# Thirteen column pairs by Strassen in the input projection, and four filler tiles per attention head

## The chip, the cores and the metric

One core of one Trainium2 chip runs the whole kernel; the other cores are idle. The core has five engines that run side by side and meet through semaphores: TensorE (PE in the profile; PEld is its weight load), VectorE (DVE), ScalarE (ACT), GpSimd (POOL) and SyncE (SP). SP and POOL also issue the DMA transfers. The metric is the device time of one execution in microseconds, the median of three runs.

## The reference

One decoder layer over 512 prompt tokens and 64 sample tokens, 576 columns in all, everything in float32. What matters here is its first half:

```python
z = rmsnorm(x, g) @ w_in                       # (576, 2048) @ (2048, 7168): 56 tiles of 128 columns
rq, rk, rv, rg, dq, dk, dv = split(z)          # 8 tiles each
rq, rk = rotary(rq), rotary(rk)                # all 128 rows of a tile are turned
dq, dk = rotary(dq, 32 rows), rotary(dk, 32 rows)
ret  = retention_chunkwise(rq, rk, rv)         # 8 heads, gated by silu(rg)
diff = softmax(q1 k1) v - lam * softmax(q2 k2) v   # 4 heads; the samples also read paged keys and values
x = x + rmsnorm(concat(ret, diff) @ w_out, g2)
```

Cross-attention and a squared-ReLU MLP follow; the change does not touch them.

## The kernel before

**Products.** Each float32 operand is kept as a high and a low part (`w_hi`, `w_lo`, `act_hi`, `act_lo`), and a product is three matmuls: high by high, high by low, low by high. A tile of 128 output columns has 16 chunks of the inner dimension, three matmuls and two halves of 288 columns: 96 matmuls of 128 by 288. For each stripe of weights SP loads `w_raw` (two buffers), ACT makes `w_hi` (L1182, or L1266 for a quarter of a pair) and DVE makes `w_lo` (L1801, L1968).

**The 56 tiles of the input projection** are made in three ways.

1. `ZE` = 6 tiles plainly, at the start.
2. `IN_PAIRS` = 9 pairs of tiles by Strassen: a pair is a 2 by 2 block product in 7 products of 24 matmuls (`product`, L3019 to L3021), 168 matmuls in place of 192. In each pair DVE and ACT form the sums of weight blocks (L2016, L2020, L2035, L2038), split them, join the products (L1974) and scale them (L1979). The first `IN_TURNED` = 5 pairs are tiles of dq and dk, and each of their two tiles is also turned by DVE (`i_turn`, four operations, L1992 to L1998). DVE does the turn of pair k - 1 within its pass over pair k. On SP, `in_store(p - 2, f)` waits for that turn and stands in front of the loads of pair p, `in_load(p, 0, 0)` last.
3. The other 32 tiles (`ZR`, the retention's four groups, numbered r) are **filler**. Their matmuls are put between the small steps of the attention heads, so that PE has work while DVE and ACT do a softmax. The four differential heads take `HT` = 6 tiles each and the first four retention heads two each.

**A differential head** is written out by hand as one fixed order per engine. On PE it is: fill; transposes of keys and values; fill; and for each of four query blocks qb two score matmuls, a fill, a wait for DVE's `norm`, and transposes of the result (`at`). Then come the outputs, the samples' key pages (`page_keys`, `page_scores`), and the value pages (`page_values`, L3158), with a fill between every two steps. `fill(...)` is counted in quarters of a tile (24 matmuls, L2909); the four query blocks have 2, 3, 3 and 3 quarters. DVE runs the softmax chain of a query block (mask, maximum, bias, reciprocals, `norm`) and, behind `norm`, a `tile_end(j)`: it empties the finished filler tile (`z_ret`: seven operations where r % 4 is 0 or 1, because those tiles are turned; two operations, `z_take`, otherwise) and splits the next weights (`split`, one `lo` of 128 by 2048). Only then does it copy `at` and begin on the next query block. `d_low`, a subtraction for the head before, stands behind the last `norm`.

**Pages.** The samples' keys and values lie in pages. A head needs eight key pages and eight value pages (two DMAs each), through four buffers. POOL loads value pages 4 and 5 when `page_values(0)` has released their buffers, 6 and 7 when `page_values(1)` has; then it issues `d_load(h + 1)`, the next head's `d_z`. The 16 page numbers are read into POOL registers by `value_load` (L983), ahead of the head loop. As POOL's code is written, those reads stand behind `pool.wait_ge(v_m, 7 * IN_PAIRS - 4)`, near the end of the last pair, and in front of nothing but the heads' own transfers; the first of these is `d_load(0)`.

Of the kernel before, what the change touches and what calls it, by code (L numbers as in the profile page):

```python
# [21 lines left out]
P = 128  # L22
# [11 lines left out]
RH = 8  # L34
# [16 lines left out]
HT = 6  # L51
# [7 lines left out]
IN_PAIRS = 9  # L59
IN_TURNED = 5  # L60
# [123 lines left out]
d_fill = [(2, 3), (4, 5, 6), (7, 8, 9), (10, 11, 12)]  # L184


def program(nc, x_prompt, x_sample, mem_prompt, state_ret, cache_k, cache_v, cache_mk, cache_mv, pages,
# [5 lines left out]
    with ctx:  # L193
# [458 lines left out]
        IN0 = 16 * ALL_PAIRS  # L652
        UIN0 = DH * 2 * 16 * NPG
# [31 lines left out]
        def _(sp):  # L685
# [29 lines left out]
            def in_load(p, f, k):  # L715

                dst, done = ((r11, v_in[1]), (r12, v_in[2]), (r21, v_in[3]), (r22, v_in[0]))[2 * f + k]
                col = (ZR + ZE + 2 * p + f) * P
                sp.dma_start(dst.rearrange("p (k n) -> p k n", k=KH),
                             in_v[:, KH * k:KH * (k + 1), col:col + P]).then_inc(done, 16)  # L720

            def in_store(p, f):

                if p < 0:
                    return
                if p < IN_TURNED:
                    sp.wait_ge(v_s, 2 * IN_TURNED + 2 * p + f + 1)
                else:
                    sp.wait_ge(v_c, 6 * (p + 1) + 2 + 3 * f)
                sp.dma_start(z_d[ZE + 2 * p + f], z_out[f][:]).then_inc(s_zst[f], 16)  # L730
# [22 lines left out]
            def fill_load(r):  # L753
                col = r % 4 * RH + r // 4
                return in_v[:, :, col * P:(col + 1) * P]
# [10 lines left out]
            for r in range(2, ZR):  # L766
                sp.wait_ge(s_wlo, S_IN + ZE + r - 1)
                w_load(sp, None, r % 2, fill_load(r), KC)
                if r >= 3:
                    z_store(ZE + r - 3, ZD + r - 3, (r - 3) % 2)  # L770
# [140 lines left out]
        def _(pool):  # L911
# [33 lines left out]
            pool.wait_ge(v_s, 4 * IN_TURNED)  # L945
            pool.dma_start(in_hold[1], hold_v[1]).then_inc(i_held, 16)
            for b in range(2):
                pool.wait_ge(s_zst[b], 16 * 9)
# [16 lines left out]
            def r_load_z(h):  # L965

                for b in range(2):
                    pool.wait_ge(s_zst[b], 16 * (ZD // 2 + 2 * h + 2))
# [203 lines left out]
        def _(act):  # L1172
# [102 lines left out]
            def i_act(k):  # L1275
# [3 lines left out]
                if first:  # L1279
                    act.sem_inc(v_e, 2)  # L1280
                    act.sem_inc(v_s, 2 * IN_TURNED)
# [42 lines left out]
            for h in range(DH):  # L1324
# [12 lines left out]
                for s in range(8):  # L1337
                    qb, m = s // 2, s % 2
                    act.wait_ge(D_DVE.sem, D_DVE.of(f"bias{s}", h))
                    if s >= 2:  # L1340
                        act.wait_ge(D_PE.sem, D_PE.of(f"at{2 * qb - 1}", h))
                    K = P * (qb + 1)
                    act.wait_ge(D_ACT.sem, D_ACT.before(f"exp{s}", h))
                    D_ACT.did(nc.scalar.activation(d_p[m][:, 0:K], A[m][:, 0:K], ACT.Exp, bias=d_bias[:, s:s + 1], scale=SCALE,
                                                   accum_out=d_sum[:, s:s + 1]), f"exp{s}")
                    if s == 1 and h:
                        d_high(h - 1)
                    if s in (3, 5, 7):
                        split((s - 1) // 2)
                for p in range(DB // 2):  # L1350
                    act.wait_ge(D_PE.sem, D_PE.of(f"kt{p}", h))
                    if p:
                        act.wait_ge(D_PE.sem, D_PE.of(f"st{p - 1}", h))
                    act.wait_ge(D_ACT.sem, D_ACT.before(f"kt{p}", h))
                    for g in range(2):
                        ins = nc.scalar.activation(d_kt[g][:].rearrange("p g d -> p (g d)"), A[2 + g][:], ACT.Copy)
                    D_ACT.did(ins, f"kt{p}")
                    if p == 2:
                        split(4)
# [8 lines left out]
                split(5)  # L1368
# [422 lines left out]
        def _(dve):  # L1791
# [189 lines left out]
            def i_turn(k, f, made):  # L1981

                if k >= IN_TURNED:
                    return
                n = 2 * k + f
                z = z_out[f][0:32, :].rearrange("p (a t) -> p a t", a=2)
                if n == 0:
                    dve.wait_ge(i_held, 48)
                else:
                    dve.wait_ge(v_s, 2 * IN_TURNED + n)  # L1990
# [96 lines left out]
            def d_head(h):  # L2087
# [5 lines left out]
                def tile_end(j):  # L2093

                    r = h * HT + j - 1
                    z_ret(ZE + r, r % 2, 16 * ((ZD + r) // 2), r % 4, r // 4 * 2 + r % 4)
# [9 lines left out]
                for qb in range(PC):  # L2106
# [35 lines left out]
                tile_end(3)  # L2142
# [4 lines left out]
                tile_end(4)  # L2147
# [28 lines left out]
                tile_end(5)  # L2176
# [7 lines left out]
                tile_end(6)  # L2184
# [23 lines left out]
            def r_head(h):  # L2208
                z, tab, s0 = r_zin[h % 2], r_tab[h % 2], r_s0[h % 2]
                first = ZE + 4 * HT + 2 * h  # L2210
                stored = 16 * ((ZD + 4 * HT + 2 * h) // 2)
                turns = (first - ZE) // 4 * 2
                part = (first - ZE) % 4
# [63 lines left out]
                if h < RF - 1:  # L2277
                    z_ret(first, 0, stored, part, turns + part)
# [12 lines left out]
                if h == RF - 1:  # L2291
                    z_ret(first, 0, stored, part, turns + part)
# [11 lines left out]
                if h < RF:  # L2304
# [3 lines left out]
                    z_ret(first + 1, 1, stored, part + 1, turns + part + 1)  # L2308
# [590 lines left out]
        def _(pe):  # L2899
# [168 lines left out]
            with pe.Fori(0, DH) as h:  # L3068
                def fill(*quarters):
                    for q in quarters:  # L3070
                        for part in range(2):
                            fill_half(q, part)

                def fill_half(q, part):
                    j, part = q // 4, 2 * (q % 4) + part
# [12 lines left out]
                fill(0)  # L3088
# [12 lines left out]
                fill(1)  # L3101
                for s in range(8):
# [7 lines left out]
                    if m:  # L3110
                        fill(*d_fill[qb])
# [8 lines left out]
                fill(13)  # L3120
# [43 lines left out]
                fill(14)  # L3164
# [3 lines left out]
                fill(15)  # L3168
                page_keys(2)
                page_scores(1)  # L3170
                fill(16)
                page_keys(3)
                page_scores(2)
                fill(17)
# [4 lines left out]
                fill(18)  # L3179
# [4 lines left out]
                fill(19)  # L3184
# [15 lines left out]
                fill_half(23, 1)  # L3200
# [511 lines left out]
```

## Time and profile before

| | us |
|---|---|
| median of three runs | 2866.84 (2866.24 to 2868.13) |
| the profiled execution | 2870.36 |
| its span, first to last instruction | 2868.7 |
| PE busy in it | 2789.5 (97%) |
| DVE busy | 2087.2 (73%) |
| ACT busy | 1097.8 (38%) |
| mean granted TensorE clock | 0.988 of 2.4 GHz |

The page gives busy times per engine, the chain of work that ended last, and the costliest groups of instructions. Because PE is busy almost throughout, the useful views are those that show where it is not: the waits of PE, the chain in order of time, and the busy times of single stretches. The pairs run from 161 us to 374 us, the four differential heads from 375 us to 786 us, and the retention heads from there to some 1060 us.

### The profile page before, as it was taken

The numbers are of one execution on the slowest core, as the hardware profiler recorded it, in microseconds if no ns is written. First come the engines' busy times: TensorE is split into PE (matmuls) and PEld (weight loads), VectorE is DVE, ScalarE is ACT, GpSimd is POOL, SyncE is SP. The second block draws the span as 40 slices with busy tenths as digits, with TensorE's granted clock in tenths as the row PEclk, the third lists the DMA queues.
The fourth block names the chain that finished last, engine by engine and source line by source line (L and its number), as shares of the span: only waits on it lengthen the run. The fifth ranks groups of instructions, "written<-read, shape, count | busy, mean of one in ns | idle before, by whom it ended". The sixth has DMA issues, their size and how long they took to land.

```text
span 2868.7 us, 48373 instructions
## 1 busy us (share of the span) xinstructions
PE 2789.5 (97%) x18690; PEld 2562.7 (89%) x18690; DVE 2087.2 (73%) x2655; ACT 1097.8 (38%) x1376; POOL 276.5 (10%) x444
## 2 busy tenths in 40 slices
PE   7999999999999999999999999999989999999998
PEld 7899998999899999778899999999978888888887
DVE  6799854555466654746887777777778888888886
ACT  6333333223233323443544444444443333333332
POOL 0000013112222100000000000000010000000000
PEclk9999999999999999999999999999999999999999
DMA  6443465455567645252254444444453534444353
GB/s 219 152 115 115 124 190 176 142 167 167 182 207 232 208 163 166 65 156 74 104 162 145 144 139 149 141 148 145 134 192 126 163 100 141 153 134 150 99 178 132
DMA packets 387828, 430.36 MB, mean 150 GB/s; under 512 B 13750, under 2 KB 300716, under 8 KB 385516
## 3 DMA queue, kind: packets, MB, share of 16 engines
q1 hardware_dynamic: 345960, 269.19, 31.4%
q0 software_dynamic: 41504, 159.26, 16.0%
q8 instruction: 90, 1.47, 0.2%
q14 instruction: 46, 0.38, 0.0%
q10 hardware_dynamic: 228, 0.06, 0.0%
HBM read 342.21 MB, written 86.25 MB: 149 GB/s over the span
## 4 chain that ended last, share of the span: by engine, by line
PE 82%; DVE 8%; issue 5%; DMA 2%; ACT 1%; POOL 1%; POOLq 0%; DVEq 0%; SPq 0%; ACTq 0%
PE gemm L2909 23%; PE aux L3019 4%; PE gemm L3019 4%; PE aux L3021 4%; PE aux L3020 4%; PE gemm L3021 4%; PE gemm L3020 4%; PE gemm L3600 3%; PE gemm L3601 3%; PE gemm L3602 3%; PE aux L3600 3%; PE aux L3602 3%; PE aux L3601 3%; PE aux L3065 1%; PE gemm L2995 1%
## 5 line engine op out<-in xcount | busy, mean ns | idle before, releaser
L2909 PE MATMUL gemm<-act_hi,w_hi 128*128 128x288 f32 x1968 | 441.2, 306 | 4.2 <-DVE act_lo L2383 2.8
L2909 PE MATMUL gemm<-act_hi,w_lo 128*128 128x288 f32 x1968 | 422.2, 296 | 0.0
L2909 PE MATMUL gemm<-act_lo,w_hi 128*128 128x288 f32 x1968 | 421.9, 296 | 0.0
L2909 PEld LDWEIGHTS gemm<-act_hi,w_hi 128*128 128x128 f32 x1968 | 315.3, 189 | 34.7 <-issue 23.7
L2909 PEld LDWEIGHTS gemm<-act_hi,w_lo 128*128 128x128 f32 x1968 | 317.8, 189 | 0.0
L2909 PEld LDWEIGHTS gemm<-act_lo,w_hi 128*128 128x128 f32 x1968 | 317.7, 189 | 0.0
L1691 ACT ACTIVATE w_hi<-w_raw 128x2048 fp32r<-128x2048 f32 x60 | 115.1, 1919 | 308.4 <-PE aux L3602 178.1
L2555 DVE TENSOR_TENSOR w_lo<-w_raw,w_hi 128x1024 fp32r<-128x1024 f32 x120 | 146.6, 1222 | 108.5 <-ACT w_hi L1614 108.5
L1801 DVE TENSOR_TENSOR w_lo<-w_raw,w_hi 128x2048 fp32r<-128x2048 f32 x71 | 162.4, 2288 | 57.0 <-ACT w_hi L1182 56.4
L1182 ACT ACTIVATE w_hi<-w_raw 128x2048 fp32r<-128x2048 f32 x71 | 136.0, 1916 | 123.5 <-PE gemm L2909 64.7
L2649 DVE TENSOR_TENSOR w_lo<-w_raw,w_hi 128x2048 fp32r<-128x2048 f32 x60 | 137.3, 2289 | 24.0 <-ACT w_hi L1691 23.0
L1614 ACT ACTIVATE w_hi<-w_raw 128x1024 fp32r<-128x1024 f32 x120 | 126.1, 1052 | 51.1 <-PE gemm L3021 26.5
L3019 PE MATMUL aux<-act_hi,w_hi 128*128 128x288 f32 x480 | 141.3, 294 | 0.0
L3020 PE MATMUL aux<-act_lo,w_hi 128*128 128x288 f32 x480 | 141.2, 294 | 0.0
L3021 PE MATMUL aux<-act_hi,w_lo 128*128 128x288 f32 x480 | 141.2, 294 | 0.0
L3019 PE MATMUL gemm<-act_hi,w_hi 128*128 128x288 f32 x456 | 135.0, 296 | 2.6 <-DVE w_lo L2555 2.6
L3020 PE MATMUL gemm<-act_lo,w_hi 128*128 128x288 f32 x456 | 134.8, 296 | 0.0
L3021 PE MATMUL gemm<-act_hi,w_lo 128*128 128x288 f32 x456 | 134.8, 296 | 0.0
L2555 DVE TENSOR_TENSOR w_lo<-side_hi,w_hi 128x1024 fp32r<-128x1024 f32 x90 | 110.1, 1224 | 26.5 <-ACT w_hi L1614 26.4
L1691 ACT ACTIVATE w_hi<-side_hi 128x2048 fp32r<-128x2048 f32 x45 | 86.4, 1919 | 106.6 <-PE gemm L3602 54.6
L3019 PE MATMUL aux<-y_op,w_hi 128*128 128x288 f32 x320 | 97.3, 304 | 12.1 <-ACT side_lo L1620 5.4
L1614 ACT ACTIVATE w_hi<-side_hi 128x1024 fp32r<-128x1024 f32 x90 | 95.0, 1055 | 34.1 <-DVE side_hi L2609 33.7
(525 smaller groups left out, 7407.3 us busy)
## 6 DMA issues: line engine op xcount, KB each, us to landing
w_raw<-in_w_mlp_up SPq DMA_DIRECT2D x120, 512.0 KB, 4.2
w_raw<-in_w_in SPq DMA_DIRECT2D x37, 1024.0 KB, 5.8
w_raw<-in_w_mlp_down SPq DMA_DIRECT2D x32, 1024.0 KB, 6.3
side_hi<-in_w_mlp_down SPq DMA_DIRECT2D x32, 1024.0 KB, 7.2
w_raw<-in_w_in SPq DMA_DIRECT2D x38, 512.0 KB, 4.2
w_raw<-in_w_out SPq DMA_DIRECT2D x16, 1024.0 KB, 6.5
u_sum_scratch<-u_sum POOLq DMA_DIRECT2D x32, 512.0 KB, 2.9
z_scratch<-z_out SPq DMA_DIRECT2D x56, 288.0 KB, 2.3
```

Of the source, the lines that this page charges most:

```text
L1614: nc.scalar.activation(out, src[0], ACT.Copy).then_inc(v_h, 1)
L1691: nc.scalar.activation(dw_hi[n][:], src, ACT.Copy).then_inc(s_whi, 1)
L1801: V.tensor_tensor(w_lo[b][:], w_raw[b][:], w_hi[b][:].bitcast(F32), ALU.subtract).then_inc(s_wlo, 1)
L2555: V.tensor_tensor(out, raw, high, ALU.subtract).then_inc(v_l, 1)
L2649: V.tensor_tensor(dw_lo[n][:], src, dw_hi[n][:].bitcast(F32), ALU.subtract).then_inc(s_wlo, 1)
L2909: ins = M(out[half][:, 0:TH], w[b][:, cols], x[:, k, half * TH:(half + 1) * TH], start=first and n == 0, stop=last and n == 2)
L3019: M(out, high[:, cols], xh[:, k, :], start=start and k == 0, stop=False, skip_group_check=True)
L3020: M(out, high[:, cols], xl[:, k, :], start=False, stop=False, skip_group_check=True)
L3021: ins = M(out, low[:, cols], xh[:, k, :], start=False, stop=k == KH - 1, skip_group_check=True)
L3600: M(bank[:], high[:, k, :], dw_hi[n][:, cols], start=o < 3 and k == 0, stop=False, skip_group_check=True)
L3601: M(bank[:], low[:, k, :], dw_hi[n][:, cols], start=False, stop=False, skip_group_check=True)
L3602: ins = M(bank[:], high[:, k, :], dw_lo[n][:, cols], start=False, stop=k == 3, skip_group_check=True)
```

## The change

The table of pairs becomes a list, `IN_LIST`, of thirteen. A whole number is a pair of dq, dk or dv tiles as before; a tuple is a pair of the retention's value or gate tiles, which are not turned: (0, 2), (2, 2), (0, 3), (2, 3). The five turned pairs (6, 8, 10, 12, 14) now stand at places 1, 3, 5, 7 and 9, with a pair that isn't turned ahead of each and behind each; before they were places 0 to 4.

Those eight tiles leave the filler. `FILL` lists the 24 that stay: the rotated tiles of retention heads 0 to 3 (eight tiles) and all tiles of heads 4 to 7. `HT` goes from 6 to 4, so a differential head has 16 quarters in place of 24; the retention heads keep two tiles each, and the same ones. Filler is now counted in half units (12 matmuls): the four query blocks have 3, 3, 3 and 3 halves, and several later places have one half in place of two.

`tile_end` is called four times per head: behind the second query block's `norm`, behind the last `at`, behind `atn` and at the end. Its first call empties a tile with r % 4 = 0 in every head, which is a turned one. `d_low` moves to the third query block. POOL reads the page numbers right after its first two transfers, long before the heads.

```diff
-HT = 6
+HT = 4
...
-IN_PAIRS = 9
-IN_TURNED = 5
+IN_LIST = [16, 6, 18, 8, 20, 10, 22, 12, (0, 2), 14, (2, 2), (0, 3), (2, 3)]
+IN_PAIRS = len(IN_LIST)
...
+IN_ROT = [isinstance(p, int) and p < 16 for p in IN_LIST]
+IN_TURNED = sum(IN_ROT)
+IN_HEAD = IN_LIST.index(8)
+FILL = [4 * h + g for h in range(RF) for g in range(2)] + list(range(4 * RF, ZR))
...
-d_fill = [(2, 3), (4, 5, 6), (7, 8, 9), (10, 11, 12)]
+d_fill = [4, 7, 10, 13, 16]
...
+            pool.wait_ge(s_pg, 16)
+            page = [pool.value_load(pg[0:1, i:i + 1], min_val=0, max_val=NPOOL - 1) for i in range(DB * NPG)]
             for m in range(4):
                 pool.wait_ge(s_evac, EARLY + 1 + m // 2)
...
-
-            pool.wait_ge(s_pg, 16)
-            page = [pool.value_load(pg[0:1, i:i + 1], min_val=0, max_val=NPOOL - 1) for i in range(DB * NPG)]
...
-                if k >= IN_TURNED:
+                if not IN_ROT[k]:
                     return
...
                     if qb == 0:
                         split(0)
-                    elif qb < PC - 1:
-                        tile_end(qb)
-                    elif h:
+                    elif qb == 1:
+                        tile_end(1)
+                    elif qb == 2 and h:
                         d_low(h - 1)
...
-                tile_end(3)
+                tile_end(2)
...
-                tile_end(4)
...
-                tile_end(5)
+                tile_end(3)
...
-                tile_end(6)
+                tile_end(4)
...
-                fill(0)
+                fill(0, 2)
...
-                fill(1)
+                fill(2, 4)
...
-                        fill(*d_fill[qb])
+                        fill(d_fill[qb], d_fill[qb + 1])
...
-                fill(13)
+                fill(16, 17)
...
-                fill(14)
+                fill(17, 18)
...
-                fill(19)
+                fill(25, 26)
...
                 page_values(0)
-                fill(20)
+                fill(26, 27)
                 page_values(1)
-                fill(21)
+                fill(27, 29)
                 page_values(2)
-                fill(22)
+                fill(29, 30)
                 page_values(3)
-                fill_half(23, 0)
+                fill(30, 31)
```

## Rows read from the trace of the kernel before

**Rows 1.** The page: the chain that ended last, by engine.

```profile
PE 82%; DVE 8%; issue 5%; DMA 2%; ACT 1%; POOL 1%; POOLq 0%; DVEq 0%; SPq 0%; ACTq 0%
```

**Rows 2.** Stretches: length, busy PE, PEld, DVE, ACT, POOL (x instructions), clock, DMA.

```profile
250.50:274.04 23.54, 22.54 (x169) 22.31 (x169) 21.41 (x28) 8.39 (x11) 0.00 (x0) 1.00 0.40 115
...
329.50:351.78 22.28, 22.28 (x170) 22.28 (x169) 15.93 (x18) 8.51 (x11) 0.00 (x0) 1.00 0.36 110
381.15:485.26 104.11, 102.65 (x787) 94.56 (x788) 53.64 (x105) 29.00 (x43) 21.98 (x39) 0.98 0.56 176
485.26:586.24 100.98, 100.98 (x790) 93.07 (x789) 52.05 (x103) 30.08 (x44) 23.46 (x41) 1.00 0.52 165
```

**Rows 3.** Waits of PE, 150 to 1100 us: total us, times, longest.

```profile
PE aux L3065 <- DMA d_z<-z_scratch: 2.9, 1, 2.9
PE aux L3158 <- DMA d_vp<-in_cache_diff_v: 2.3, 2, 1.5
```

**Rows 4.** The chain in order of time within the pairs: start, us, what.

```profile
256.07 4.09 DMA w_raw<-in_w_in
260.19 1.13 DVE side_hi L2020
```

**Rows 5.** The chain over the whole span, at heads 0 and 2.

```profile
381.15 3.47 PE aux L3065 x20
384.62 3.70 PE gemm L2909 x24
...
586.40 2.18 PE aux L3065 x20
588.58 3.19 PE gemm L2909 x24
592.21 6.39 PE gemm L2909 x48
599.58 9.58 PE gemm L2909 x72
610.67 9.58 PE gemm L2909 x72
```

**Rows 6.** DVE by time, head 2, query blocks 0 to 2: start, us.

```profile
595.13 2.29 DVE L1801 TENSOR_TENSOR w_lo<-w_raw,w_hi 128x2048 fp32r<-128x2048 f32 x1
...
598.75 0.29 DVE L2140 COPY d_at<-aux 128x128 f32<-128x128 f32 x1 [1.33 <-PE aux L3065]
...
602.73 0.45 DVE L1909 TENSOR_TENSOR r_t<-gemm,rcs 128x288 f32<-128x288 f32 x1
...
606.24 2.28 DVE L1801 TENSOR_TENSOR w_lo<-w_raw,w_hi 128x2048 fp32r<-128x2048 f32 x1
...
609.41 0.42 DVE L2140 COPY d_at<-aux 128x256 f32<-128x256 f32 x1 [0.89 <-PE aux L3065]
...
613.54 0.62 DVE L2130 SCALAR_TENSOR_TENSOR d_p<-d_p,d_rl 128x384 f32<-128x384 f32 x1
```

**Rows 7.** POOL in order of time: start, us; idle before it in brackets.

```profile
372.16 2.13 POOL L979 DMA_DIRECT2D d_z<-z_scratch  x3 [9.39 <-issue]
...
567.73 2.13 POOL L988 DMA_DIRECT2D d_kp<-in_cache_diff_v  x4 [11.89 <-PE aux L3158]
...
571.69 2.13 POOL L988 DMA_DIRECT2D d_vp<-in_cache_diff_v  x4 [1.83 <-PE aux L3158]
```

**Rows 8.** SP by time, head 2: weight load beside value pages.

```profile
672.44 0.37 SPq L636 DMA_DIRECT2D w_raw<-in_w_in  x1
```

**Rows 9.** The chain over the span, value pages of head 2.

```profile
674.25 6.10 DMA d_vp<-in_cache_diff_v
```

**Rows 10.** Granted clock around two stops of PE; columns as in Rows 2.

```profile
378.30:381.15 2.85, 0.00 (x1) 0.03 (x1) 0.51 (x1) 0.00 (x0) 1.32 (x3) 1.00 0.95 304
381.15:384.57 3.42, 3.42 (x21) 3.28 (x22) 0.39 (x2) 2.39 (x4) 0.00 (x0) 0.66 1.02 399
...
477.67:481.08 3.41, 3.41 (x37) 3.21 (x38) 0.58 (x2) 0.31 (x1) 1.66 (x4) 1.00 1.04 384
```

More of the change, by code:

```diff
@@ L58 @@
 ZE = 6
-IN_PAIRS = 9
-IN_TURNED = 5
+IN_LIST = [16, 6, 18, 8, 20, 10, 22, 12, (0, 2), 14, (2, 2), (0, 3), (2, 3)]
+IN_PAIRS = len(IN_LIST)
+IN_TILES = [[(ZR + p + f, p + f) if isinstance(p, int) else (p[1] * RH + p[0] + f, ZD + 4 * (p[0] + f) + p[1]) for f in range(2)]
+            for p in IN_LIST]
+IN_ROT = [isinstance(p, int) and p < 16 for p in IN_LIST]
+IN_TURNED = sum(IN_ROT)
+IN_HEAD = IN_LIST.index(8)
+FILL = [4 * h + g for h in range(RF) for g in range(2)] + list(range(4 * RF, ZR))
+FILL_TURNS = [sum(r % 4 < 2 for r in FILL[:i]) for i in range(len(FILL))]
+ZB = ZE // 2 + IN_PAIRS
 ZQ = ZT - 2 * IN_PAIRS
@@ L652, in program @@
         IN0 = 16 * ALL_PAIRS
+        V_S0 = 2 * (IN_PAIRS - IN_TURNED) + 2
         UIN0 = DH * 2 * 16 * NPG
@@ L725, in in_store @@
                     return
-                if p < IN_TURNED:
-                    sp.wait_ge(v_s, 2 * IN_TURNED + 2 * p + f + 1)
+                if IN_ROT[p]:
+                    sp.wait_ge(v_s, V_S0 + 2 * sum(IN_ROT[:p]) + f + 1)
                 else:
                     sp.wait_ge(v_c, 6 * (p + 1) + 2 + 3 * f)
-                sp.dma_start(z_d[ZE + 2 * p + f], z_out[f][:]).then_inc(s_zst[f], 16)
+                sp.dma_start(z_d[IN_TILES[p][f][1]], z_out[f][:]).then_inc(s_zst[f], 16)
             for n in range(EARLY, ZE):
@@ L751, in _, with fill_load @@
                 in_load(p, 0, 0)
-            def fill_load(r):
+            def fill_load(i):
+                r = FILL[i]
                 col = r % 4 * RH + r // 4
@@ L765, in _ @@
                 in_store(IN_PAIRS - 1, f)
-            for r in range(2, ZR):
+            for r in range(2, len(FILL)):
                 sp.wait_ge(s_wlo, S_IN + ZE + r - 1)
@@ L967, in r_load_z @@
                 for b in range(2):
-                    pool.wait_ge(s_zst[b], 16 * (ZD // 2 + 2 * h + 2))
+                    pool.wait_ge(s_zst[b], 16 * (ZB + (h + 1 if h < RF else 2 * h - 2)))
                 pool.dma_start(r_zin[h % 2][:], zr[h]).then_inc(r_zin_full[h % 2], 16)
@@ L1347, in _ @@
                         d_high(h - 1)
-                    if s in (3, 5, 7):
-                        split((s - 1) // 2)
+                    if s in (3, 7):
+                        split((s + 1) // 4)
                 for p in range(DB // 2):
@@ L1981, in i_turn @@
             def i_turn(k, f, made):
-                if k >= IN_TURNED:
+                if not IN_ROT[k]:
                     return
-                n = 2 * k + f
+                n = 2 * sum(IN_ROT[:k]) + f
                 z = z_out[f][0:32, :].rearrange("p (a t) -> p a t", a=2)
@@ L2210, in r_head @@
                 first = ZE + 4 * HT + 2 * h
-                stored = 16 * ((ZD + 4 * HT + 2 * h) // 2)
-                turns = (first - ZE) // 4 * 2
-                part = (first - ZE) % 4
+                stored = 16 * (ZB + 2 * HT + h)
                 def own(name, ins):
@@ L2277, in r_head @@
                 if h < RF - 1:
-                    z_ret(first, 0, stored, part, turns + part)
+                    z_ret(first, 0, stored, FILL[first - ZE] % 4, FILL_TURNS[first - ZE])
                 elif h >= RF:
@@ L2291, in r_head @@
                 if h == RF - 1:
-                    z_ret(first, 0, stored, part, turns + part)
+                    z_ret(first, 0, stored, FILL[first - ZE] % 4, FILL_TURNS[first - ZE])
                 if h < RF:
@@ L2307, in r_head @@
                     own("lo", V.tensor_tensor(r_ylo[:], r_y[:], r_yhi[:].bitcast(F32), ALU.subtract))
-                    z_ret(first + 1, 1, stored, part + 1, turns + part + 1)
+                    z_ret(first + 1, 1, stored, FILL[first + 1 - ZE] % 4, FILL_TURNS[first + 1 - ZE])
                 else:
@@ L3068, in _, with fill, fill_half @@
             with pe.Fori(0, DH) as h:
[L3069 to L3075, printed above, removed]
+                def fill(first, end):
+                    for n in range(first, end):
+                        fill_half(n)
+                def fill_half(n):
+                    j, part = n // 8, n % 8
                     if part == 0:
@@ L3167, in _ @@
                 page_scores(0)
-                fill(15)
+                fill(18, 20)
                 page_keys(2)
                 page_scores(1)
-                fill(16)
+                fill(20, 22)
                 page_keys(3)
                 page_scores(2)
-                fill(17)
+                fill(22, 23)
                 page_scores(3)
@@ L3178, in _ @@
                 D_PE.did(ins, "sn")
-                fill(18)
+                fill(23, 25)
                 after(D_DVE, "dsel", h)
```

20 lines of the change are left out of this document (9 added, 11 removed).

## The prediction
> **What bounds the kernel now.** I read the chain of work that ended last first: 82% of it is PE [rows 1]. So time is won where PE gets less to do or stops less, and lost where it begins to stop. The reader should therefore look at PE's own stops next, stage by stage. The busy times by stretch show three kinds of stage. A pair that isn't turned takes 22.28 us with PE busy throughout and DVE busy for 15.9; a turned pair takes 23.54 us, with DVE busy for 21.4 and PE stopped for about a microsecond. Four pairs look like the latter (places 2 to 5, where a turn lies within DVE's pass). A differential head takes 101.0 us with PE busy throughout, and head 0 takes 3.1 us more [rows 2]. In the heads PE waits for data in two places only: 2.9 us for the first `d_z`, and 2.3 us for value pages, 1.5 of them in head 0 [rows 3]. All the rest is covered by filler, and the change takes a third of the filler away. So the question is which softmax chains and which transfers are longer than the filler that is left.
>
> **The change, part by part.** The sum is made against the profiled execution, 2870.36 us with a span of 2868.7; the median of the runs, 2866.84, is 3.5 lower, and I apply the difference to it.
>
> *Fewer matmuls.* 72 filler matmuls take 9.58 us [rows 5], so a tile of 96 takes 12.77, and eight tiles fewer are -102.2 us. Four more pairs at 22.28 [rows 2] are +89.1. Net: **-13.1**. Every place that had filler keeps at least half a unit, so the number of switches between filler and head work stays.
>
> *The turned pairs.* The chain there shows why PE stops: a weight load of 4.09 us stands ahead of DVE's subtraction [rows 4], and SP issues that load only after the store of a tile that DVE has just turned. DVE's pass plus the load is longer than PE's 22.28 us. With turned and other pairs in turn, two passes hold 21.4 + 15.9 = 37.3 us of DVE work plus one or two loads of some 4 us of which DVE waits for a part, against 44.6 us of PE work. So DVE catches up in every second pair. I take all four stops away: 4 x (23.54 - 22.28) = **-5.0** (bounds -5.0 and +1.3, if all five turned pairs stop). The added pairs end as the old ones did, with pairs that aren't turned.
>
> *Page numbers.* POOL's queue shows 9.39 us between the constants and the first `d_z` in which it waits for nothing and reads numbers [rows 7]. Moved forward, these reads fall into a time in which POOL waits for the first outputs anyway, so they cost nothing there; the `d_z` of head 0 is issued some 9.4 us sooner and lands before PE wants it. PE stood still 2.85 us for it [rows 10]. It also ran slow afterwards: the 20 transposes took 3.47 us where head 2 takes 2.18, and the 24 matmuls 3.70 in place of 3.19 [rows 5], with a mean clock of 0.66 [rows 10], that is, partly at 1.2 GHz. That is 1.8 more. Together **-4.7** (bounds -4.7 and -2.9). The transfers that now meet the last weight loads are small against their slack: the next weights are wanted some ten microseconds later.
>
> So far -22.8 us. Now what the filler no longer covers.
>
> *The third query block, in every head.* I replay head 2, whose `tile_end` behind the second block empties a turned tile, as the changed kernel's does in all heads. PE: the fill behind the first scores begins at 592.21; with 36 matmuls (4.79) it ends at 597.00. The stretch from the old fill's end (598.60) to the next fill's start (599.58) is 0.98, so the next fill runs from 597.98 to 602.77; the next such stretch is 609.16 to 610.67, 1.51, so the third fill runs from 604.28 to 609.07 [rows 5]. Then PE wants the third block's `norm`. DVE: `w_lo` ends at 597.42, where it used to wait for PE's transposes until 598.75. From that copy to the end of the second `norm` took 3.98, which gives 601.40. Emptying the turned tile and `w_lo` took 602.73 to 608.52, 5.79: 607.19. The copy and the third chain took 609.41 to 614.16, 4.75, of which a little was a wait for PE: 611.8 to 611.9 [rows 6]. So PE stops for 2.7 us. Before, two thirds more fill covered it. Queued behind this wait on PE are the transposes and scores of the last block, and so everything else. Four heads: **+10.8** (bounds +9.6 and +11.6). In the fourth block DVE has only `d_low` behind `norm` in place of a tile, and by the same replay its chain ends half a microsecond before its fill; no stop there.
>
> *Value pages.* POOL issued pages 4 and 5 at 567.73 and pages 6 and 7 at 571.69 [rows 7], 3.96 us apart, which is one quarter of filler and one `page_values`. PE asks for each of the two groups two such steps after the step that freed their buffers. In the changed kernel one of the two steps has half the filler in both cases, so PE asks 1.6 us sooner. In head 2 SP's weight load began at 672.44 [rows 8], and the last page landed at 674.25 + 6.10 = 680.35 [rows 9], 7.9 us after it. So the pages are as late as before while PE is 1.6 us earlier: +1.6 in each head that waits now, and +0 to +1.6 for each of the groups that don't. The weight load also moves: in heads 2 and 3, where the third tile isn't turned, it begins with pages 4 and 5 and these come late. Some 1.5 per head: **+6** (bounds 0 and +9).
>
> Here the Trainium skill speaks against that term. In "DMA: Bandwidth & Descriptors", section "Queues, rings and completion order", it says that each DMA engine takes turns between the queues packet by packet. POOL's pages would then not stand behind SP's weight load, and by that rule this term would be nothing and the sum 6 us less. The trace does not agree well: a 128 KB page beside a weight load took 6.10 us [rows 9].
>
> *Key pages.* Between the first two `page_keys` there is half the filler too, and pages 4 and 5 are wanted 1.6 us sooner. No wait shows there before, so the cost lies between 0 and 6.4; I take **+1**, since in half of the heads the weight load comes earlier than these pages and is done.
>
> *The clock.* After the stop of 2.85 us PE ran partly at 1.2 GHz and lost 1.8 us; after the stop of 1.5 us that ended at 477.67 the clock stayed at 1.00 [rows 10]. The new stops of 2.7 us lie near the longer one. I count half of the four: 2 x 1.8 = **+3.6** (bounds 0 and +14.4, if it falls after both new stops of every head).
>
> Sum: -22.8 + 10.8 + 6 + 1 + 3.6 = -1.4 us. Profiled execution 2869.0, median **2865.4**.
>
> **The rivals.**
>
> 1. *Covered after all: faster.* If the pages land in time and the clock stays, the sum is -22.8 + 10.8 = -12: 2855. For it: pages alone land quickly, POOL's issues come sooner after each other than before, and the rule above. Against: two heads wait for pages already with more filler [rows 3]. It decides whether a page lands within some 6 us of the step that freed its buffer.
> 2. *The clock falls at each new stop: slower.* The place is the stretch behind the third block's `norm` and behind `page_values`, eight stops in the four heads. At 1.8 us each that is 14.4 in place of 3.6: +9.4, 2876. It decides from the stop's length: 2.85 us was enough, 1.5 was not [rows 10]. For it: 2.7 lies close to 2.85. Against: the stops behind the pages should be shorter than 2.5.
> 3. *The pairs don't gain.* If the load still comes late in each turned pair, five stops of 1.26 stand where four stood: +6.3 on the sum, 2871.7. For it: the order on SP is unchanged, a store of a turned tile still stands ahead of the load. Against: the pair behind a turned one leaves DVE 6 us of idle time [rows 2].
>
> **How the numbers follow.** A run of this kernel can be told from no change at about 0.2%, 5.7 us. Forecast 0.45, rival 1 0.28, rival 2 0.20, rival 3 0.07. Forecast and rival 3 lie within 0.2%, and spread a little over both edges: faster 0.29, same 0.49, slower 0.22. The range reaches from rival 1 to rival 2: 2855 to 2876. It takes in the bounds of the pages and of half the clock; all upper bounds at once (2881) lie outside.
>
> **What would show it.** Pairs: every pair 22.3 us from place 2 on, and no waits of PE for `w_lo` there but at the first pair. Page numbers: POOL issues the first `d_z` right behind the constants, PE's wait for it is gone and the first transposes take 2.2 us. Third query block: PE waits for the L2130 of that block (its line in the new kernel), once per head, 2.7 us each; no such wait in the other blocks. Pages: PE's waits at `page_values` grow from 2.3 us to some 8 in all. Clock: stretches at 1.2 GHz behind those stops in about half of the heads. A head should then take some 79 to 82 us. I am wrong if PE's stop in the third block is missing or much longer, which would mean that DVE's order there isn't what I read; if the pages' wait is nothing; or if the pairs run at another pace than 22.3.

## The result, and the profile after

| | before | after |
|---|---|---|
| median, us | 2866.35 | 2879.09 |
| ratio to before, 95% interval | | 1.0048 [1.0039, 1.0057] |
| the profiled execution, us | 2870.36 | 2881.04 |
| its span, us | 2868.7 | 2879.5 |
| mean granted TensorE clock | 0.988 | 0.984 |

The changed kernel is slower by 12.7 us; the forecast was 1.4 us less, in a range that ended at 2876. The prediction is wrong on the sign and by 3 us on its range.

The page of the changed kernel, its busy times and its chain by engine (before: [rows 1]):

```profile
PE 2785.6 (97%) x18594; PEld 2552.7 (89%) x18594; DVE 2124.5 (74%) x2699; ACT 1117.5 (39%) x1412; POOL 276.5 (10%) x444
PE 82%; DVE 8%; issue 6%; ACT 2%; DMA 1%; POOL 1%; DVEq 0%; POOLq 0%; ACTq 0%
```

PE is busy for 3.9 us less than before and the span is 10.8 us longer: PE stands still more. Where it does so is in the waits of PE from 150 to 1100 us (total us, times, longest), against [rows 3]:

```profile
PE aux L3069 <- DVE d_p L2137: 11.2, 4, 3.1
PE aux L3161 <- DMA d_kp<-in_cache_diff_v: 6.0, 4, 2.0
PE aux L3161 <- DMA d_vp<-in_cache_diff_v: 4.7, 2, 2.6
...
PE aux L3069 <- DMA d_kp<-in_cache_diff_k: 3.7, 4, 1.7
```

The first line is the third block's `norm`, once per head. The next two are value pages, the last is key pages. The waits for `d_z` and for the pairs' `w_lo` are gone. The stretches of two pairs (a rotated one is turned in the first), of the four heads and of PE around three stops follow (columns as in [rows 2]):

```profile
206.00:228.30 22.30, 22.30 (x171) 22.30 (x170) 20.54 (x26) 8.54 (x12) 0.00 (x0) 1.00 0.30 86
228.30:250.50 22.20, 22.20 (x169) 22.20 (x169) 16.74 (x19) 8.45 (x12) 0.00 (x0) 1.00 0.52 158
460.66:545.97 85.31, 77.62 (x598) 68.22 (x597) 47.89 (x101) 25.28 (x41) 23.49 (x42) 0.98 0.56 177
545.97:632.19 86.22, 78.91 (x598) 69.42 (x597) 49.52 (x104) 26.34 (x42) 23.46 (x41) 0.96 0.50 159
632.19:716.20 84.01, 78.74 (x597) 69.56 (x596) 45.37 (x97) 26.33 (x42) 23.44 (x41) 0.96 0.51 167
716.20:798.00 81.80, 76.08 (x574) 66.14 (x573) 43.32 (x91) 26.33 (x42) 22.71 (x38) 0.96 0.52 167
...
655.00:657.69 2.69, 0.00 (x1) 0.01 (x1) 2.35 (x8) 0.92 (x4) 0.00 (x0) 0.88 1.12 310
657.69:661.10 3.41, 3.41 (x8) 1.89 (x8) 2.34 (x4) 0.00 (x0) 0.64 (x1) 0.60 0.05 12
571.82:575.20 3.38, 3.38 (x8) 1.83 (x8) 2.31 (x4) 0.00 (x0) 1.46 (x2) 0.51 0.21 79
704.71:708.10 3.39, 3.39 (x26) 3.01 (x27) 0.00 (x0) 0.00 (x0) 1.58 (x3) 0.51 1.04 381
```

Read the clock column. A head before had 1.00, and 0.98 where the clock fell once [rows 2]. Now the four heads have 0.98 and three times 0.96. The last three lines show where that comes from: behind the third block's stop (657.69, 571.82) and behind a stop at the value pages (704.71) PE works at 0.5 to 0.6 of 2.4 GHz, that is mostly at 1.2 GHz. The trace has seven such stretches in the heads, behind all four `norm` stops and behind three stops at the pages; before there was one. From the mean clocks the loss is 0.02 x 85.3 + 0.04 x (86.2 + 84.0 + 81.8) = 11.8 us, an estimate since the column has two digits. Seven is the count of one execution: the mean clock of the eight runs lies between 0.982 (2886.93 us) and 0.987 (2874.95 us), so it isn't the same in each.

DVE's side of the stop at 655.00, by time in head 2 (start, us; answers [rows 6]):

```profile
641.08 2.29 DVE L1808 TENSOR_TENSOR w_lo<-w_raw,w_hi 128x2048 fp32r<-128x2048 f32 x1
...
647.22 0.45 DVE L1916 TENSOR_TENSOR r_t<-gemm,rcs 128x288 f32<-128x288 f32 x1
...
650.73 2.28 DVE L1808 TENSOR_TENSOR w_lo<-w_raw,w_hi 128x2048 fp32r<-128x2048 f32 x1
652.93 0.42 DVE L2147 COPY d_at<-aux 128x256 f32<-128x256 f32 x1
...
656.94 0.62 DVE L2137 SCALAR_TENSOR_TENSOR d_p<-d_p,d_rl 128x384 f32<-128x384 f32 x1
```

Here is the order that the prediction replayed: rotation from 647.22, `w_lo` until 653.0, then the third chain until 657.56, with no pause. PE goes on at 657.69.

### The profile page after: what moved, and what is told of

It reads as the page before. It is cut to its first block, busy times and chain, and to the rows that moved or that the text cites. A ratio compares the mean times of both kernels' runs of the same rounds, so it can differ in the third digit from the quotient of the medians.

```text
span 2879.5 us, 48354 instructions
## 1 busy us (share of the span) xinstructions
PE 2785.6 (97%) x18594; PEld 2552.7 (89%) x18594; DVE 2124.5 (74%) x2699; ACT 1117.5 (39%) x1412; POOL 276.5 (10%) x444
## 4 chain that ended last, share of the span: by engine, by line
PE 82%; DVE 8%; issue 6%; ACT 2%; DMA 1%; POOL 1%; DVEq 0%; POOLq 0%; ACTq 0%
PE gemm L2913 16%; PE aux L3023 5%; PE aux L3025 5%; PE aux L3024 5%; PE gemm L3023 5%; PE gemm L3025 5%; PE gemm L3024 5%; PE gemm L3603 3%; PE gemm L3605 3%; PE gemm L3604 3%; PE aux L3603 3%; PE aux L3604 3%; PE aux L3605 3%; PE gemm L2999 1%; PE aux L3069 1%
## 5 line engine op out<-in xcount | busy, mean ns | idle before, releaser
L2913 PE MATMUL gemm<-act_hi,w_hi 128*128 128x288 f32 x1712 | 387.9, 308 | 4.7 <-DVE act_lo L2387 3.2
L2913 PE MATMUL gemm<-act_hi,w_lo 128*128 128x288 f32 x1712 | 368.0, 297 | 0.0
L2913 PE MATMUL gemm<-act_lo,w_hi 128*128 128x288 f32 x1712 | 367.6, 296 | 0.0
L2913 PEld LDWEIGHTS gemm<-act_hi,w_hi 128*128 128x128 f32 x1712 | 275.1, 190 | 37.0 <-issue 25.4
L2913 PEld LDWEIGHTS gemm<-act_lo,w_hi 128*128 128x128 f32 x1712 | 277.2, 190 | 0.0
L2913 PEld LDWEIGHTS gemm<-act_hi,w_lo 128*128 128x128 f32 x1712 | 277.1, 190 | 0.0
L1698 ACT ACTIVATE w_hi<-w_raw 128x2048 fp32r<-128x2048 f32 x60 | 115.1, 1919 | 308.6 <-PE aux L3605 177.6
L1808 DVE TENSOR_TENSOR w_lo<-w_raw,w_hi 128x2048 fp32r<-128x2048 f32 x63 | 144.1, 2287 | 44.1 <-ACT w_hi L1191 43.6
L1191 ACT ACTIVATE w_hi<-w_raw 128x2048 fp32r<-128x2048 f32 x63 | 120.4, 1912 | 93.3 <-PE gemm L2913 33.7
L3025 PE MATMUL aux<-act_hi,w_lo 128*128 128x288 f32 x528 | 155.4, 294 | 0.0
L3024 PE MATMUL aux<-act_lo,w_hi 128*128 128x288 f32 x528 | 155.4, 294 | 0.0
L2653 DVE TENSOR_TENSOR w_lo<-w_raw,w_hi 128x2048 fp32r<-128x2048 f32 x60 | 137.3, 2289 | 24.0 <-ACT w_hi L1698 23.0
L3023 PE MATMUL gemm<-act_hi,w_hi 128*128 128x288 f32 x504 | 149.2, 296 | 2.6 <-DVE w_lo L2559 2.6
L3024 PE MATMUL gemm<-act_lo,w_hi 128*128 128x288 f32 x504 | 149.0, 296 | 0.0
L3025 PE MATMUL gemm<-act_hi,w_lo 128*128 128x288 f32 x504 | 148.9, 295 | 0.0
```

The lines of the kernel that those rows point to most:

```text
L1698: nc.scalar.activation(dw_hi[n][:], src, ACT.Copy).then_inc(s_whi, 1)
L1808: V.tensor_tensor(w_lo[b][:], w_raw[b][:], w_hi[b][:].bitcast(F32), ALU.subtract).then_inc(s_wlo, 1)
L2653: V.tensor_tensor(dw_lo[n][:], src, dw_hi[n][:].bitcast(F32), ALU.subtract).then_inc(s_wlo, 1)
L2913: ins = M(out[half][:, 0:TH], w[b][:, cols], x[:, k, half * TH:(half + 1) * TH], start=first and n == 0, stop=last and n == 2)
L3023: M(out, high[:, cols], xh[:, k, :], start=start and k == 0, stop=False, skip_group_check=True)
L3024: M(out, high[:, cols], xl[:, k, :], start=False, stop=False, skip_group_check=True)
```

## The experiments

All times are medians beside the kernel before on the same chip; ratios are to that kernel, which took 2866.0 to 2866.4 us in all sets, so that a run can also be set against the changed kernel's 2879.09. The theory after the result is that the stops were read rightly and that the clock was mis-sized, and then the pages. Its rivals are that the clock costs little and the loss is elsewhere; and that the pages are late because PE asks sooner, or because a weight load runs beside them.

### PE busy where it would stand still

```diff
                         fill(d_fill[qb], d_fill[qb + 1])
+                        if qb == 2:
+                            after(D_DVE, "at1", h)
+                            for k in range(18):
+                                M(A[2][:, 0:TH], w_hi[1][:, 0:P], act_hi[:, k % KC, 0:TH], start=True, stop=True)
```

> The changed kernel with 18 idle matmuls of 288 columns per head, into a bank that is free, placed behind the third block's filler: PE computes where it would stand still. They leave nothing out. Theory (the stop itself and the fall of the clock behind it are separate costs, and the fall costs some 1.7 us each): the 72 added matmuls of 133 ns fill 9.6 us that were lost anyway, the four half-clock stretches at 486, 572, 657 and 742 us are gone, and the time falls by 4 x 1.7 = 6.8, to some 2872. Rival (the stretches at half clock cost nothing that counts, the loss is the stops alone): no change, 2879. Second rival (the clock falls for the amount of matmul work, not for the stops): not faster, up to 2889.

Measured (e_clock_norm): 2870.99 us, ratio 1.0018 [1.0009, 1.0027]. 72 matmuls more, and 8 us less than the changed kernel. First a line of its waits, then two of its stretches, the dummies and the scores behind them in head 2 (columns as above):

```profile
PE aux L3069 <- DVE d_p L2137: 1.4, 4, 0.6
```

```profile
654.00:657.70 3.70, 3.45 (x24) 2.99 (x23) 3.32 (x9) 1.00 (x4) 0.00 (x0) 1.00 0.90 246
657.70:661.10 3.40, 3.40 (x21) 2.68 (x21) 2.97 (x8) 0.83 (x3) 1.45 (x2) 1.00 0.09 33
```

The wait went from 11.2 to 1.4, which is the dummies' own time (72 x 133 ns = 9.6 us) and gains nothing; the totals of the waits for value pages and for key pages are within 0.4 us of the changed kernel's. The gain is the clock: 1.00 in the stretch that had 0.60, and no slow stretch behind any of the four stops. Three slow stretches are left in the heads, all behind stops at the value pages. The ratios differ by 0.0030, with some 0.0013 either way, which is 8.6 us for four falls: about 2 us each (1.2 to 3.1). The theory stands; the rival that the slow stretches cost nothing, and the one that more matmuls slow the clock, fall.

### Another first tile

`FILL` in another order, so that a head begins with a tile that DVE only scales (18, 19, 22 or 23), and the retention heads wait for their tiles by a table:

```diff
-FILL = [4 * h + g for h in range(RF) for g in range(2)] + list(range(4 * RF, ZR))
+FILL = [18, 0, 1, 4, 19, 5, 8, 9, 22, 12, 13, 16, 23, 17, 20, 21] + list(range(6 * RF, ZR))
+FILL_FROM = [2, 3, 4, 6, 7, 8, 10, 12]
...
-                    pool.wait_ge(s_zst[b], 16 * (ZB + (h + 1 if h < RF else 2 * h - 2)))
+                    pool.wait_ge(s_zst[b], 16 * (ZB + FILL_FROM[h]))
```

> The changed kernel with its filler tiles in another order, so that the first tile of each head is one that DVE only scales and doesn't rotate. DVE's work between the second and the third block's norm shrinks by some 2.6 us (3.5 for a rotated tile against 0.9). Theory (DVE's order there makes PE's stop of 2.7 us, and that stop the fall of the clock): the four waits of 2.7 go to 0.1 to 0.3, the four falls behind them go too: -10.5 - 6.8 = -17, some 2862. Rival (the rotation only moves, and DVE is late in the fourth block or behind the new samples' weights instead): a new wait of 1 to 2.5 us per head there, time 2869 to 2879.

Measured (e_first_plain): 2871.63, ratio 1.0017 [1.0008, 1.0026], less than half of the gain expected. Its waits:

```profile
PE aux L3162 <- DMA d_vp<-in_cache_diff_v: 10.6, 4, 3.0
...
PE aux L3070 <- DMA d_kp<-in_cache_diff_k: 4.5, 4, 2.1
PE aux L3281 <- DVE r_kd L2237: 4.4, 2, 3.2
PE aux L3162 <- DMA d_kp<-in_cache_diff_v: 3.0, 4, 1.0
...
PE aux L3070 <- DVE d_p L2138: 0.3, 1, 0.3
```

The stop at `norm` is gone, as the theory had it. But the value pages take 13.6 in place of 10.7, and the first retention head 4.4 where it was 1.6; both expectations missed where the gain would go. The clock still falls six times between 460 and 800 us, now behind those stops. The rotation is now in the third tile. DVE makes the next `w_lo` behind it, and SP's weight load, which that `w_lo` releases, starts at 689.84 in head 2, with pages 6 and 7 (from 689.60).

### The weight load away from the pages

One DVE operation moved: the `w_lo` for the next head's first tile stands behind the scaling by the root.

```diff
-                    if j < HT:
+                    if j < HT - 1:
                         split(j)
...
                 d_scale(h, "rt", "", slice(0, TP))
+                split(3)
```

> The changed kernel with one move on DVE: the next head's first w_lo, whose end lets SP load 1 MB of weights, stands behind the scaling by the root (reciprocal and two products) in place of ahead of it, some 5 us later. Theory (value pages are late because that load runs beside them: 4.5 to 6.4 us a page beside it, 2.4 to 2.9 without): pages 4 to 7 land in under 4 us, PE's waits at the value pages fall from 10.7 to under 2.5, the three falls of the clock behind them go (2 us each, as e_clock_norm showed): -8 to -15, 2864 to 2871. Rival (a page takes as long without the load; POOL's issue, one at a time, is the limit): the waits stay at 8 to 11, 2877 to 2880. Second rival (the load then delays the next head's d_z): a new wait of 2 to 6 us at the transposes of d_z in three heads.

Measured (e_load_late): 2866.11, ratio 0.9997 [0.9988, 1.0006]: 13 us below the changed kernel. The transfers issued for the last value pages of head 2, first in the changed kernel (697 to 702 us), then here (691 to 695 us): KB of each, median us to landing.

```profile
w_raw<-in_w_in SPq DMA_DIRECT2D x1, 1024.0 KB, 6.3
d_kp<-in_cache_diff_v POOLq DMA_DIRECT2D x4, 128.0 KB, 5.6
d_vp<-in_cache_diff_v POOLq DMA_DIRECT2D x4, 128.0 KB, 4.9
```

```profile
d_kp<-in_cache_diff_v POOLq DMA_DIRECT2D x4, 128.0 KB, 2.4
d_vp<-in_cache_diff_v POOLq DMA_DIRECT2D x4, 128.0 KB, 2.5
```

The same pages land in half the time when the load isn't beside them. In heads 0 and 1, where the load had lain beside pages 6 and 7, these took 6.4 to 6.5 us and now take 3.6, with SP's store of a tile still near them. All waits for value pages that are left in this kernel:

```profile
PE aux L3162 <- DMA d_kp<-in_cache_diff_v: 0.9, 2, 0.6
```

10.7 became 0.9, and the falls behind the pages went too. So the load makes the pages late, and POOL's issue does not. No wait for `d_z` came up, though the load now takes 12.4 to 16.0 us beside the next head's transfers; the first retention head waits 0.8 for its tiles.

### More cover for the pages, by a move of filler

The load stays; one half unit per head goes from behind the transposes of `d_z` to between the second and third group of value pages, and all in between shifts by one.

```diff
-d_fill = [4, 7, 10, 13, 16]
+d_fill = [3, 6, 9, 12, 15]
...
-                fill(2, 4)
+                fill(2, 3)
...
-                fill(27, 29)
+                fill(26, 29)
```

> The changed kernel with one half unit of filler (12 matmuls, 1.6 us) moved per head, from between the transposes of d_z and the first scores to between the second and the third group of value pages; the weight load stays where it is. Theory (PE asks for these pages 1.6 us sooner than before, and the pages' landing is set by the load beside them): the waits at the value pages fall from 10.7 by 1.6 per head, to 4 to 5; some of the falls of the clock behind them go: -6.4 less what DVE loses in the first blocks, -5 to -9, 2870 to 2874. Rival (the load moves forward with PE and the pages stay as late as PE is early): waits of 9 to 11, 2878 to 2880. Second rival (DVE, which works without a pause in the first three blocks, turns the 1.6 us into a longer wait at the third norm): that wait 11 to 17 in place of 11.2, 2876 to 2880.

Measured (e_pages_cover): 2882.02, ratio 1.0057 [1.0042, 1.0071]. The waits, and with them the second rival:

```profile
PE aux L3069 <- DVE d_p L2137: 15.6, 4, 4.2
PE aux L3069 <- DMA d_kp<-in_cache_diff_k: 7.6, 4, 2.0
...
PE aux L3161 <- DMA d_vp<-in_cache_diff_v: 3.4, 2, 1.8
PE aux L3161 <- DMA d_kp<-in_cache_diff_v: 0.8, 2, 0.4
```

Value pages fell from 10.7 to 4.2, by 6.5 or 1.6 per head, as the theory had it for the pages. Their cover and the load are two halves of one sum. But the third `norm` took 4.4 more and the key pages 3.9, together more than the 6.5. In the first three blocks DVE sets the pace, and a half unit taken away ahead of it is only a longer wait. The key pages now meet a weight load that begins together with them (677.85 and 677.87 us in head 2, where it began 1.0 us ahead of them before the move), and they landed in 5.4 to 5.7 us.

### The two small parts alone

In the kernel before, the nine pairs in another order, in two versions (the waits of SP and POOL follow the list as in the change), and the page numbers early:

```diff
-IN_PAIRS = 9
-IN_TURNED = 5
+IN_LIST = [6, 16, 8, 18, 10, 20, 12, 14, 22]
+IN_PAIRS = len(IN_LIST)
```

> The kernel before, its nine pairs in another order alone: 6, 16, 8, 18, 10, 20, 12, 14, 22 (rotated and other pairs in turn; two rotated ones meet once). Theory (two passes of DVE in turn are shorter than two pairs of PE): three to four stops of 1.26 us gone, -3.8 to -5.0, some 2862. Rival (the load behind a rotated tile's store is late wherever that pair stands): four or five stops stay, 0 to +1.3, 2866 to 2868.

Measured (e_turns_apart): 2874.62, ratio 1.0028 [1.0016, 1.0039]; an expectation that missed. The pairs' waits are gone but for 0.4 us, and head 0 lost twice as much:

```profile
PE aux L3068 <- DMA d_z<-z_scratch: 10.4, 1, 10.4
...
PE gemm L2912 <- DVE w_lo L2033: 2.3, 1, 2.3
```

Pair 14, rotated, stands second to last. SP's store of it stands ahead of the first filler's weights, and POOL waits for the last rotation ahead of the page numbers and the `d_z`. With both parts together (the reads of the numbers no longer stand there):

> The kernel before with the order of e_turns_apart and with the page numbers read early; six filler tiles per head and nine pairs as before. Theory: -3.8 to -5.0 for the pairs and -4.7 for head 0's first tiles (wait of 2.85 and the slow stretch behind it), together -8.5 to -9.7, some 2857, below both kernels. Rival (reading early delays the stores that stand behind it on POOL, or the wait goes to the rotation table instead): -4 to -5 only, 2862.

Measured (e_both): 2867.12, ratio 1.0002 [0.9993, 1.0011]; the `d_z` wait is 5.9. So I put two pairs that aren't rotated at the end:

```diff
+IN_LIST = [6, 8, 16, 10, 18, 12, 14, 20, 22]
```

> The kernel before, its nine pairs in the order 6, 8, 16, 10, 18, 12, 14, 20, 22: as e_turns_apart, but the last two pairs are not rotated; rotated ones meet twice. Theory (the pairs' stops go when DVE catches up in between, and e_turns_apart lost time only because a rotated pair stood second to last, ahead of the first filler's weights on SP and of the d_z loads on POOL): two to four stops of 1.26 us gone, -2.5 to -5.0, some 2862; head 0's wait for d_z stays at 2.9. Rival (each rotated pair that isn't early delays head 0): d_z wait above 5 us, 2868 to 2874.

Measured (e_turns2): 2864.78, ratio 0.9994 [0.9985, 1.0003], which can't be told from no change. The waits can. First the pairs' waits of the kernel before in this view (beside [rows 3]), 4.3 us, then those here, 1.7, with 3.0 for `d_z`:

```profile
PE aux L3019 <- DVE w_lo L1968: 2.2, 2, 1.2
PE gemm L3019 <- DVE w_lo L1968: 2.1, 2, 1.1
```

```profile
PE aux L3068 <- DMA d_z<-z_scratch: 3.0, 1, 3.0
...
PE aux L3022 <- DVE w_lo L1971: 1.2, 1, 1.2
...
PE gemm L3022 <- DVE w_lo L1971: 0.5, 1, 0.5
```

Then the numbers alone:

> The kernel before with the page numbers read early, and nothing else. Theory: PE's wait for the first d_z (2.85 us) and the slow stretch behind it (1.8) go: -4.7, some 2861. Rival (the wait goes to the rotation table or the last pair's scaling instead): 0 to -2, 2864 to 2866.

Measured (e_pages_early): 2861.62, ratio 0.9988 [0.9979, 0.9997], 1 to 6 us less. POOL's queue, where [rows 7] had 9.39 us of issue ahead of the first `d_z`:

```profile
361.07 0.57 POOL L952 DMA_DIRECT2D rcs<-const_rcs  x1 [57.85 <-PE aux L3021]
361.69 2.12 POOL L981 DMA_DIRECT2D d_z<-z_scratch  x3
```

The `d_z` wait and the slow stretch behind it are gone. Theory confirmed in mechanism and, within the interval, in size.

### What is left when the covers fit

The order of tiles and the later load together:

> The changed kernel with e_load_late's move and e_first_plain's order of tiles together. Theory (the two causes are separate, and e_first_plain's gain went into value pages because the rotated third tile put the weight load beside pages 6 and 7): no wait at the third norm, under 3 us at the value pages, key pages 4 to 5, one or two falls of the clock: -11 (norm) - 8 (four falls) - 8 to -13 (pages and their falls) + 3 (longer wait at the first retention head) against the changed kernel, some 2850 to 2856, below the kernel before by 10 or more. Rival (pages stay late whatever the load does): 2868 to 2872 as e_first_plain.

Measured (e_best2): 2855.03, ratio 0.9964 [0.9951, 0.9978]: 24 us below the changed kernel, where the two alone gave 7.5 and 13. The two causes are separate. No stop at `norm` is left but 0.3 us, 3.0 at the value pages, and one fall of the clock in the heads, behind 2.2 us at the first retention head. Two more steps against what this trace still showed:

```diff
                     key_page(h, i)
+                if h == DH - 1:
+                    r_load(0)
                 for i in range(4):
```

> e_best2 with one move on POOL: the table and the state of the first retention head are loaded ahead of the last head's value pages, not behind them. Theory (DVE waited for them beside the weight load, 2.2 us, and the clock fell behind that stop at 778 us): that wait and that fall go, -2 to -4, some 2852. Rival (DVE is late there because of the rotated last tile): no change, 2855.

Measured (e_best5): 2853.08, ratio 0.9958 [0.9944, 0.9973]. The theory fell: the wait for `r_kd` is 3.2 us with the table there early, and the clock falls behind it as before. The rival, that DVE is late because of the rotated last tile, could be right. So the last head's last tile became one that isn't rotated, and the key pages got their half unit:

```diff
+FILL = [18, 0, 1, 4, 19, 5, 8, 9, 22, 12, 13, 16, 23, 17, 20, 26, 21, 24, 25] + list(range(27, ZR))
+FILL_FROM = [2, 3, 4, 6, 7, 9, 10, 12]
...
-                fill(17, 18)
+                fill(17, 19)
...
-                fill(18, 20)
+                fill(19, 21)
...
-                fill(20, 22)
+                fill(21, 22)
```

> e_best5 with two more moves: one of the two half units between the third and the fourth group of key pages goes to between the first two groups, and the last head's last tile is not rotated. Theory (pages 4 and 5 of the keys get 1.6 us more cover, pages 6 and 7 had over 3 us to spare): the waits at the key pages fall from 3.6 to under 1; DVE comes some 2.6 us sooner to the first retention head: -2.5 to -6 against e_best2, some 2850. Rival (the value pages then wait longer, since all that follows is earlier): 2853 to 2855.

Measured (e_best4): 2848.03, ratio 0.9935 [0.9921, 0.9950], the fastest of all: 18 us below the kernel before and 31 below the changed one. The wait for `r_kd` is 1.6 again. Two moves were made at once, but over the runs the wait goes with the tile: 1.2 to 1.6 where the last head's last tile isn't rotated (the changed kernel, e_load_late, this one), 3.4 to 4.4 in the three where it is. So that rival was right. What PE still waits for in the heads, and two of the heads as stretches:

```profile
PE aux L3164 <- DMA d_kp<-in_cache_diff_v: 2.1, 3, 0.9
...
PE aux L3164 <- DMA d_vp<-in_cache_diff_v: 0.8, 1, 0.8
...
PE aux L3072 <- DMA d_kp<-in_cache_diff_k: 0.3, 1, 0.3
```

```profile
462.04:539.21 77.17, 75.84 (x597) 67.41 (x596) 45.29 (x96) 25.27 (x41) 23.42 (x42) 1.00 0.59 185
539.21:615.78 76.57, 75.65 (x597) 67.46 (x596) 46.92 (x99) 26.32 (x42) 23.39 (x41) 1.00 0.58 180
```

A head of 101.0 us [rows 2] has become one of 76.6: 24.4 less for two tiles of 12.77, with 0.9 us of stops left in it. The clock is 1.00. That is the gain of fewer matmuls that the changed kernel gave away.

## Why the prediction was wrong

| step | forecast, us | measured |
|---|---|---|
| fewer matmuls | -13.1 | pairs of 22.2 to 22.3; 24.4 per head once PE hardly waits |
| the turned pairs | -5.0 | -4.3 (all of these waits gone) |
| page numbers | -4.7 | -2.9 for the wait, the slow stretch gone too |
| third query block | +10.8 | +11.2 |
| value pages | +6 | +8.4 (10.7 less 2.3) |
| key pages | +1 | +3.7 |
| the clock | +3.6 | some +11.8 |

The measured terms add to some +13 with -13.1 and -4.7 for the first and third; the profiled executions differ by 10.7 and the medians by 12.7. The 2.3 us between lie ahead of the heads: PE begins head 0 79.5 us later than before (460.66 against 381.15), where 89.1 - 4.3 - 2.9 gives 81.9.

**The step that failed is the clock.** Its mechanism was in the sum and its price per fall, 1.8, was about right (2, with a wide interval). The count was wrong. The prediction took half of four stops of 2.7 us, because 2.85 lay above and 1.5 below, and none behind the pages, whose stops it held to be shorter. The trace has all four, and three of the page stops, of 1.9 to 2.6 us. The choice lay between two rows far apart, and the stop of 2.7 lay much nearer to the one with the fall; by that, all four would have been the likelier value. It wasn't certain either: with the load moved (e_load_late), three of the four `norm` stops had a fall behind them and one of 2.7 us had none. What decides in such a case stays open. This is rival 2's mechanism, which the prediction gave 0.20. Its price of 2876 is 3 us short because the pages were longer, too.

**Value pages: right mechanism, size short.** The prediction counted the 1.6 us by which PE asks sooner, with the load where it was or a little earlier. The moved filler showed that those 1.6 us count in full. The moved load showed that the rest, and all the wait, hangs on a load that lies beside the pages. In heads 2 and 3 the load lay beside pages 4 and 5 and PE waited 1.9 to 2.0 us for them, as the prediction named it; in heads 0 and 1 it lay beside pages 6 and 7, and PE waited 2.2 and 2.6 us for those.

The prediction set against its own term that each DMA engine takes turns between queues packet by packet (the Trainium skill, "DMA: Bandwidth & Descriptors", section "Queues, rings and completion order"), and took it to mean that the load costs the pages nothing; its sum did not go by that. The runs fit the rule and not that reading: in head 2 a page took 2.4 to 2.5 us alone and 4.9 to 5.6 beside the load, about twice as long, as by turns between two queues it would.

**Key pages** were taken at 1 of bounds 0 and 6.4, because in half of the heads the load was to come earlier than these pages and be done. It was done in none: in all four heads of the changed kernel SP's load begins 1.0 us ahead of POOL's issue of key pages 4 and 5 and takes 5.6 to 6.0 us. In head 2 (start, us; then KB of each, median us to landing):

```profile
672.97 0.37 SPq L644 DMA_DIRECT2D w_raw<-in_w_in  x1
673.96 2.35 POOL L997 DMA_DIRECT2D d_kp<-in_cache_diff_k  x4 [12.05 <-PE aux L3069]
```

```profile
w_raw<-in_w_in SPq DMA_DIRECT2D x1, 1024.0 KB, 5.6
d_kp<-in_cache_diff_k POOLq DMA_DIRECT2D x4, 128.0 KB, 4.6
```

All four heads waited: three for 0.6 to 0.7 us and head 0 for 1.7. With pages of 2.5 us, as alone, the last would have landed by 678.8 and PE, which asked at 679.7, would not have waited; that is an estimate, since no run took this load away.

**Right** were the third block (four waits, 2.7 to 3.1 us each, none in the other blocks; gone when the first tile isn't rotated), the pairs' pace and the page numbers. Rival 1 was wrong for the change as written; with another order of tiles, the weight load later and the key pages covered, its 2855 was reached and passed. Rival 3 was wrong: no wait for `w_lo` is left in the pairs of the changed kernel. It is right on one point: in e_turns_apart a late rotated pair does delay the loads behind its store, and cost more than the stops did.

A head took 81.8 to 86.2 us against 79 to 82 forecast, which is the same error once more: over the four heads 8.2 us of clock, and 2.4 and 2.7 of pages.

Two figures of the prediction don't come out of its own terms. Its upper bounds add to +26.7, or 2893, and not to 2881, which is what they give with the clock kept at 3.6 and the page numbers at -4.7; so the range was narrower than the bounds of its own terms, and 2879 lies within those. And ahead of the third `norm` the old fill was not two thirds longer than the new but 78% (192 matmuls against 108).

## What to carry to other kernels

When filler is taken out of a tuned stage, replay the other engines' order for the stops, as was done here, but price each new stop with the clock that follows it: a stop of 2.7 us cost near 5 (2.8 of standing still and some 2 of clock). Before adding cover, look at what makes the other side late; one `w_lo` moved by some 5 us, so that its weight load didn't lie beside small urgent transfers, was worth 13 us, and filler moved to the same place from ahead of a stretch in which DVE never paused was worth nothing. A part of an edit tried alone must keep what the edit kept around it: here, pairs that aren't rotated at the end.

## What the runs showed of the hardware

The granted clock fell to 1.2 GHz behind stops of PE that were shorter than the 2.85 us seen before. In the heads of the profiles here, the shortest stop with a slow stretch behind it took 1.8 us (e_pages_cover); in the changed kernel stops of 1.9 and 2.0 us had one. Stops of 2.6 us (e_clock_norm) and 2.7 us (e_load_late) had none. Ahead of each of them PE had been busy at 2.4 GHz. Useless matmuls in such a stop, 2.4 us of them, kept the clock up and made the kernel 8 us faster.

A weight load of 1 MB took 5.6 to 6.0 us beside the key pages of the changed kernel and 6.2 to 6.3 beside the value pages of its heads 2 and 3. With the load moved it took 12.4 to 16.0 beside the next head's transfers, with no wait of PE for it: what counts is who is late, not how long a transfer lasts.
